# Placement of the on-chip tiles, and the order of the last weight splits in the attention's output projection, in a two-layer hybrid decoder

**Profiler page.** How to read it: one execution, slowest core, us unless ns; L and a number is a source line. 1 busy time by engine, 2 the same in 40 slices (tenths; PEclk the granted TensorE clock), 3 DMA queues, 4 the chain that set the end, 5 groups by cost and what they waited for, 6 DMA issues and landing times.

```text
span 1219.3 us, 19440 instructions
## 1 busy us (share of the span) xinstructions
PE 1201.7 (99%) x6120; PEld 1007.2 (83%) x6120; DVE 800.6 (66%) x1214; ACT 671.8 (55%) x1117; POOL 160.5 (13%) x282
## 2 busy tenths in 40 slices
PE   6999999999999999999999999999999999999997
PEld 5888888779898888888888888887899988888886
DVE  6776646697656576665476665478866557666655
ACT  6555545666555565553475554377556346555544
POOL 1000001673100100000010000036532001000001
PEclk9999999999999999999999999999999999999999
DMA  8555565453554365555465555554535535555563
GB/s 339 188 192 193 175 208 172 164 195 116 179 174 152 126 205 175 185 203 193 161 210 176 195 198 190 190 199 151 181 125 177 167 109 180 180 193 176 200 206 125
DMA packets 32917, 220.06 MB, mean 180 GB/s; under 512 B 4273, under 2 KB 4529, under 8 KB 8769
## 3 DMA queue, kind: packets, MB, share of 16 engines
q1 hardware_dynamic: 32544, 218.98, 53.1%
q10 hardware_dynamic: 288, 0.02, 0.0%
HBM read 217.93 MB, written 1.05 MB: 180 GB/s over the span
## 4 chain that ended last, share of the span: by engine, by line
PE 94%; DVE 1%; issue 1%; DMA 1%; POOL 1%; ACT 0%; SPq 0%; DVEq 0%; ACTq 0%; POOLq 0%
PE acc L469 29%; PE acc L471 28%; PE acc L470 28%; PE tb L530 4%; DMA raw<-in_gu 1%; PE mb L622 1%; PE acc L780 1%; PE mb L764 1%; DVE w_lo L1185 1%; PE mb L715 0%; PE mb L699 0%; DVE xT_lo L1191 0%; DVE w_lo L1179 0%; PE mb L684 0%; ACT w_hi L873 0%
## 5 line engine op out<-in xcount | busy, mean ns | idle before, releaser
L1185 DVE SCALAR_TENSOR_TENSOR w_lo<-raw,gains,w_hi 128x512 fp32r<-128x512 f32 x580 | 417.2, 781 | 45.0 <-ACT w_hi L873 44.3
L469 PE MATMUL acc<-w_hi,xT_hi 128*128 128x512 f32 x1024 | 406.8, 397 | 5.4 <-DVE w_lo L1572 4.4
L873 ACT ACTIVATE w_hi<-raw,gains 128x512 fp32r<-128x512 f32 x580 | 370.2, 713 | 64.7 <-PE acc L471 64.4
L471 PE MATMUL acc<-w_hi,xT_lo 128*128 128x512 f32 x1024 | 399.8, 390 | 0.0
L470 PE MATMUL acc<-w_lo,xT_hi 128*128 128x512 f32 x1024 | 399.6, 390 | 0.0
L469 PEld LDWEIGHTS acc<-w_hi,xT_hi 128*128 128x128 f32 x1024 | 192.7, 188 | 49.2 <-DVE w_lo L1572 4.8
L471 PEld LDWEIGHTS acc<-w_hi,xT_lo 128*128 128x128 f32 x1024 | 192.6, 188 | 40.9
L470 PEld LDWEIGHTS acc<-w_lo,xT_hi 128*128 128x128 f32 x1024 | 192.9, 188 | 37.8
L1179 DVE TENSOR_TENSOR w_lo<-raw,w_hi 128x1024 fp32r<-128x1024 f32 x112 | 123.7, 1146 | 73.0 <-ACT w_hi L867 71.9
L867 ACT ACTIVATE w_hi<-raw 128x1024 fp32r<-128x1024 f32 x112 | 105.4, 990 | 77.2 <-PE acc L471 77.2
L938 ACT ACTIVATE th<-acc,r_half 128x256 f32<-128x256 f32 x88 | 41.9, 476 | 189.0 <-PE acc L471 188.2
(11 more groups left out here) (173 smaller groups left out, 1234.7 us busy)
## 6 DMA issues: line engine op xcount, KB each, us to landing
raw<-in_gu SPq DMA_DIRECT2D x92, 1024.0 KB, 5.1
raw<-in_down SPq DMA_DIRECT2D x32, 1024.0 KB, 5.1
raw<-in_in SPq DMA_DIRECT2D x24, 1024.0 KB, 5.2
raw<-in_kv SPq DMA_DIRECT2D x16, 1024.0 KB, 5.1
raw<-in_down SPq DMA_DIRECT2D x16, 768.0 KB, 4.2
raw<-in_out SPq DMA_DIRECT2D x8, 1024.0 KB, 5.2
raw<-in_q SPq DMA_DIRECT2D x8, 1024.0 KB, 5.1
raw<-in_o SPq DMA_DIRECT2D x8, 1024.0 KB, 5.1
```

The costliest lines, as they stand in the source:

```text
L469: pe.matmul(o, st_hi, mv_hi, start=first, stop=False)
L471: return pe.matmul(o, st_lo, mv_hi, start=False, stop=last)
L873: act.activation(w_hi[:, slot, k, :], raw[:, slot, k, :], ACT.Copy, scale=gains[:, ds(g, 1)]).then_inc(s_hi, 1)
L1185: dve.scalar_tensor_tensor(w_lo[:, slot, k, :], raw[:, slot, k, :], gains[:, ds(g, 1)], w_hi[:, slot, k, :].bitcast(F32), ALU.mult, ALU.su ...
```

**Starting point.**

- median of 3 runs: 1221.34 us (1220.83 to 1221.46)
- the profiled execution's time: 1221.25 us
- its span: 1219.3 us
- TensorE matmul busy: 1201.7 us (99%)
- TensorE weight load busy: 1007.2 us (83%)
- VectorE busy: 800.6 us (66%)
- ScalarE busy: 671.8 us (55%)
- GpSimd busy: 160.5 us (13%)
- granted TensorE clock: 0.999
- read from HBM: 217.93 MB, 180 GB/s over the span

**Task.**

```
for l in range(2):
    x = x + 0.5 * rmsnorm(swiglu(rmsnorm(x, g1), w_gate, w_up, w_down), g2)      # width 2816
    x = x + rmsnorm(hybrid_mixer(rmsnorm(x, g3), ...) , g4)                      # retention + gated linear attention
    # cross-attention into 256 memory tokens, 4 heads of 256
    h, m = rmsnorm(x, g5), rmsnorm(mem, g6)
    q, (k, v) = h @ w_q, split(m @ w_kv)
    o = softmax(q @ k.T / 16) @ v
    x = x + rmsnorm(o @ w_o, g7)
    x = x + 0.5 * rmsnorm(swiglu(rmsnorm(x, g8), w_gate2, w_up2, w_down2), g9)
```

**Change tried.** Four tiles, `ident`, `ones`, `rope_c` and `gains`, are declared first; they take 512 + 512 + 512 + 384 = 1920 bytes of each partition. Thirteen small tiles of statistics and `yss` become views of one tile `stats`, and `gaT` (1024 bytes) becomes a view of `pr1`, so that the overlaid region, too, begins at a multiple of 2048 bytes. In the attention, the two pieces of the first half of chunk `C_O + 1` are split behind heads 0 and 1, and its second half behind head 3, ahead of the first square and the first gain.

```diff
+        ident = sb("ident", [P, P])
+        ones = sb("ones", [P, P])
+        rope_c = sb("rope_c", [P, TT, DK])
+        gains = sb("gains", [P, LAYERS * N_GAINS * KD])
         raw = sb("raw", [P, 4, 4, COL])
         w_hi = sb("w_hi", [P, 4, 4, COL], F32R)
...
-        ident = sb("ident", [P, P])
-        ones = sb("ones", [P, P])
         decay = sb("decay", [P, 2, 2, TOK])
...
-        rope_c = sb("rope_c", [P, TT, DK])
         rope_s = sb("rope_s", [P, TT, DK])
-        gains = sb("gains", [P, LAYERS * N_GAINS * KD])
...
-        yss = sb("yss", [P, TT, 2])
-        xss = sb("xss", [P, TT])
-        v_post = sb("v_post", [P, TT])
...
+        stats = sb("stats", [P, 15, TT])
+        yss = stats[:, 13:15, :]
+        xss = stats[:, 0, :]
+        v_post = stats[:, 1, :]
...
-        gaT = sb("gaT", [RANK, TOK])
...
+        gaT = pr1[0:RANK, 1].rearrange("p r i -> p (r i)")
...
-            def split_hi(l, ci, h, i=None):
+            def split_hi(l, ci, h, i=None, parts=(0, 1)):
...
-                    for a, b in pieces(nk):
+                    for a, b in [pieces(nk)[part] for part in parts]:
                         act.activation(w_hi[:, slot, a:b, :], raw[:, slot, a:b, :], ACT.Copy).then_inc(s_hi, 2)
...
                 for h in range(XH):
                     head_hi(h)
-                split_hi(l, C_O + 1, 0)
+                    if h < 2:
+                        split_hi(l, C_O + 1, 0, parts=(h,))
+                split_hi(l, C_O + 1, 1)
                 y_square(l, 2, Q_O, 0, 0)
-                split_hi(l, C_O + 1, 1)
                 boundary(l, 2, Q_O + 1, C_O + 1)
...
                 for h in range(XH):
                     head_lo(h)
-                split_lo(l, C_O + 1, 0)
+                    if h < 2:
+                        split_lo(l, C_O + 1, 0, parts=(h,))
+                split_lo(l, C_O + 1, 1)
                 y_gain(l, 2, Q_O, 0, 0)
-                split_lo(l, C_O + 1, 1)
                 boundary(l, 2, Q_O + 1, C_O + 1)
```

More of the change, by code:

```diff
@@ L174, in program @@
         half_neg = sb("half_neg", [P, 8])
-        yss = sb("yss", [P, TT, 2])
-        xss = sb("xss", [P, TT])
-        v_post = sb("v_post", [P, TT])
[L178 to L185, removed]
+        stats = sb("stats", [P, 15, TT])
+        yss = stats[:, 13:15, :]
+        xss = stats[:, 0, :]
+        v_post = stats[:, 1, :]
+        r_post = stats[:, 2, :]
+        v_pre = stats[:, 3, :]
+        r_pre = stats[:, 4, :]
+        r_half = stats[:, 5, :]
+        c_half = stats[:, 6, :]
+        r_8 = stats[:, 7, :]
+        r_16 = stats[:, 8, :]
+        n_16 = stats[:, 9, :]
         hss = sb("hss", [P, TT, 8])
@@ L189, in program @@
         f_head = sb("f_head", [P, TT, 8])
-        mss = sb("mss", [P, TT])
-        v_mem = sb("v_mem", [P, TT])
-        r_mem = sb("r_mem", [P, TT])
+        mss = stats[:, 10, :]
+        v_mem = stats[:, 11, :]
+        r_mem = stats[:, 12, :]
         smax = sb("smax", [P, XH, TT])
@@ L658, in gate_logits @@
                     for r in range(2):
-                        mm = pe.matmul(mb[1][:, r * TOK:(r + 1) * TOK], w_a2_l[:, r * P:(r + 1) * P], gaT[:, :],
+                        mm = pe.matmul(mb[1][:, r * TOK:(r + 1) * TOK], w_a2_l[:, r * P:(r + 1) * P], gaT,
                                        start=True, stop=True)
@@ L1167, in _, with split_lo @@
         def _(dve):
-            def split_lo(l, ci, h, i=None, ks=None):
+            def split_lo(l, ci, h, i=None, ks=None, parts=(0, 1)):
                 lay = l
@@ L1365, in mixer @@
                 dve.wait_ge(s_rrow, l + 1)
-                dve.tensor_tensor(gaT[:, :], mb[0][0:RANK, 0:TOK], r_row, ALU.mult).then_inc(s_mf[0], 1)
+                dve.tensor_tensor(gaT, mb[0][0:RANK, 0:TOK], r_row, ALU.mult).then_inc(s_mf[0], 1)
                 split_lo(l, C_IN + 2, 1)
```

**Effect.** The edit hardly moved the run time (-0.21%).

| | before | after |
|---|---|---|
| median of 17 runs | 1221.14 us (1220.43 to 1221.88) | 1218.76 us (1217.31 to 1219.88) |
| ratio | | 0.9979, 95% interval 0.9973 to 0.9985 |
| span of the profiled execution | 1219.3 us | 1216.0 us |
| TensorE matmul busy | 1201.7 us | 1199.8 us |
| granted TensorE clock | 0.999 | 0.999 |

By the medians the kernel became 2.4 us faster; by the ratio, 0.21%. The spans differ by more than the medians (3.3 us), in part because the waits at the start vary from run to run.

A forecast was written before the change was run, and what follows sets the result against it. The prediction took TensorE to bound the kernel everywhere. Its terms summed as 1221.3 - 0.7 (wait) - 3.1 (placement) = 1217.5 us; it forecast 1217.8 us, range 1208 to 1220.9 us.

The forecast's parts named there:

- What bounds the kernel: Whole kernel: TensorE, busy 1201.7 of 1219.3 us, waiting only 10.1 us; gains must come from waits or matmul pace.
- The wait in the output projection: Attention's output projection: splitting the last half chunk before the first square removes about 0.35 us in both layers, 0.7 us.
- The cause given for the slower pace of hT and mT: Passes with hT or mT stationary: tiles starting off a 128-byte step slow them; alignment returns about 2.5 ns a matmul.
- Its size: Alignment gain on 1056 matmuls with hT and 192 with mT stationary: 3.1 us.
- A term left out: Passes with mT as moving tile: not visibly slow, so nothing counted, though moving tiles may gain too.
- The hope for more: All passes: aligned weights might quicken them, so the range reaches down to 1208 us.
- the other side: hT and mT passes: placement gives nothing and equal starts collide, 1223.1 us; chance of slower 0.08.
- The rival: hT and mT passes: slower pace comes from ScalarE, VectorE and loads, not addresses; chance of slower 0.08.
- Its second half: All tiles starting at the same step collide: 0.5 ns a matmul, some 2.5 us over five thousand.

**Why the time was forecast well and its main reason was not.**

**The main cause.** The changed kernel takes 1218.76 us instead of 1221.14 us because of two independent effects. First, the overlaid tiles now start at the same offset modulo 2048 bytes as the weights that TensorE reads beside them. `hT` is the feed-forward sub-layers' transposed activation, `mT` the memory's. Matmuls with hT stationary start 2.1 ns closer together (238.31 to 236.17 us for 1038 of them, -2.14 us) and 192 with mT stationary give 0.34 us; 384 matmuls that move mT against stationary weights lose 1.27 us by the same step. Net -1.2 us. Second, in the attention's output projection the last weight half is ready before TensorE comes to it: 34.39 to 33.08 us in two layers, -1.31 us. Together -2.5 us, against -2.4 us in the medians. With the placement changed alone the kernel took 1219.59 us, with the order changed alone 1219.74, each against 1221.31.

**What bounds the kernel: right.** The prediction looked for the gain in TensorE's few waits and in the pace of its matmuls, as TensorE was busy for 1201.7 of 1219.3 us. Both turned out to be the places. It said 1217.8 us, 0.3 above its own sum of 1217.5; 1218.76 came.

**The wait in the output projection: mechanism right, size too small.** The prediction said that splitting the last weight half ahead of the first square would end TensorE's wait for it, and took the recorded idle time, 0.35 us a layer, 0.7 us in all. The wait is gone, and the 72 matmuls of the projection got 0.66 and 0.65 us shorter. The idle time leaves out that the matmul ahead of the stop and the one behind it don't overlap: their starts stand 0.73 and 0.33 us apart instead of 0.23 and 0.23. With the order changed alone the 72 matmuls took 16.56 us, with the placement changed alone 17.18.

**The cause given for the slower pace of hT and mT: wrong.** The prediction saw that passes with hT and mT stationary ran at 0.229 us a matmul and passes with xT at 0.226, and laid this to hT's and mT's own address being off a 128-byte step. With everything shifted by 64 bytes, so that no large tile was on such a step, the kernel took 1218.67 us, just as fast. With hT alone shifted by 128 bytes, so that it was on such a step, it took 1224.64 us. What counts is the distance between the tile being loaded and the weights that stream: at 0 bytes 222 matmuls in a row take 50.46 us, at 1216 bytes 50.92, at 64 and at 128 bytes 51.88. xT had been fast before the change because it had the weights' own offset of 128, not because 128 is a good number. The traces before the change could not tell these two apart: no pair of tiles in them shared a distance and differed in offset. The change set both the offsets and the distances to zero, so the right reading and the wrong one forecast the same gain for these passes; that the wrong one came out near is luck.

**Its size: near by luck.** 3.1 us was forecast for the gain with hT and mT stationary, 2.48 us came, as the difference was 2.1 and 1.8 ns a matmul and not 2.5; the starts are recorded in steps of 0.01 us, and over the 9 matmuls that hT's pace was read from, one step is 1 ns a matmul.

**A term left out.** That moving mT could be touched was counted as nothing. Those passes ran at 118.0 ns a matmul before and 121.4 after, 1.27 us in all. xT as the moving tile ran at 120.8 ns before, at distance 0: so the traces of before already had a moving tile that was slower at distance 0 than mT at 1216. The two misses, 0.6 us too little for the wait and 1.9 us too much for the placement (1.27 left out and 0.62 oversized), are why 1217.5 us as a sum came out 1.3 us low.

**The hope for more, and the other side.** The range, 1208 to 1220.9 us, reached down that far in case aligned weights quickened every pass. They did not: xT's passes keep their distance and their pace. The rival, that the slow pace came from what the other engines did, is excluded: with hT's region 64 bytes off, 12 matmuls took 2.80 us in a stretch without any other engine, just as with VectorE and ScalarE busy, and kept that pace where the loads had ended too; in the changed kernel 12 took 2.72. Its second half, that tiles at one and the same offset cost time, was priced at 0.5 ns on five thousand matmuls. It held for one kind of pass only, the 384 matmuls that move mT, and there it was 3.3 ns.

**What to carry to other kernels.**

When TensorE is the bound, compare its start-to-start pace by pair of tiles, averaged over a hundred matmuls or more; a difference of 2 ns over a thousand matmuls is 2 us, and busy time or mean durations hide it. To mend it, shift one tile of the pair by padding and measure, since it is the distance of the two that matters: a pad of 64 bytes at the top of the whole layout did nothing (1218.67 against 1218.76 us), while the same pad between two large tiles cost 6.0 us. A short wait of TensorE in a stream of matmuls should be priced by the gaps between starts, about twice its recorded idle time here.

**What the runs showed of the hardware.**

- The pace of fp32r matmuls of 128x512 depends on where the stationary tile starts against the streaming one: 227.3 ns at distance 0 (50.46 us for 222, the first gap of 0.32 us among them), 229.4 at 1216 bytes, 233.7 at 64 and at 128 bytes, with all other engines idle or not. Only these four distances were tried; the pace at others stays open. A distance of 512 bytes more made no difference: the slices for the second token tile lie that far behind those for the first, and a pass of 24 matmuls takes 5.44 us over either in the changed kernel, and 5.60 over either with the tiles 64 bytes apart. So the pace seems to repeat at least every 512 bytes, and "distance 0" stands for a multiple of 512. Whether it repeats sooner was not tried.
- For matmuls of 256 columns with the weights stationary it is the reverse: 121.4 ns at distance 0, 118.0 at 1216 bytes and 118.5 (45.51 us for 384) with mT 64 bytes from the weights. With mT and the weights both at 64 it is 121.4 again (46.60 us), so here too the distance counts. An estimate from these sums: with hT at distance 0 and mT at 1216 the kernel would gain another 0.9 us (1.27 less 0.34); that was not tried.
- A likely mechanism is that the load of the next stationary tile and the stream of the moving one read SBUF at the same time and delay each other at some distances. That is argued, not shown: no run separates the two reads. The Trainium skill, on the page "TensorE: Matmul & The Clock Gate" (Step-by-step: what each phase is for), says that TensorE reads SBUF by two independent ports, one for the streaming operand and one for the weight load. The Trainium skill's page "SBUF — State Buffer" (SBUF: two separate sides) says that TensorE's accesses never wait on another engine's. The trace agrees with the second: with hT 64 bytes from the weights, every block of 12 matmuls from 146.7 to 191.5 us takes 2.80 us, with VectorE and ScalarE busy (2.80 and 2.77 us of one block) or idle. If the two ports never disturbed each other, no cost by distance would be expected, and the runs show one, up to 6.4 ns a matmul; here the measurement decides, and where in TensorE's reads the cost arises stays open.
